# The first norm in three groups of tiles, and a new order of the turns, modulation products and first projection blocks

**Profiler page.** The page is one execution under the profiler, slowest core; times in us unless marked ns, Lnnn a source line. Parts: engine busy times, 40 slices in busy tenths (PEclk is TensorE's granted clock), DMA queues, the critical chain, the costliest instruction groups (busy, mean ns, idle before and its releaser), DMA issues.

```text
span 854.1 us, 14510 instructions
## 1 busy us (share of the span) xinstructions
PE 831.7 (97%) x6037; PEld 457.1 (54%) x6037; DVE 492.7 (58%) x1197; ACT 236.9 (28%) x466; POOL 63.1 (7%) x73
## 2 busy tenths in 40 slices
PE   6999999999999998999999999999999999999995
PEld 5798899899898876333333333333333333333322
DVE  3676542859366566476546556456456456465436
ACT  5657543544253335020110110110111011011005
POOL 1000000000000003110010011011011011010033
PEclk9999999999999999999999999999999999999998
DMA  9955625352318938999999999999999999999983
GB/s 327 303 204 195 226 73 197 122 187 87 124 49 346 361 124 305 412 408 430 413 410 428 411 410 430 411 411 429 412 409 423 418 410 421 419 411 412 427 347 156
DMA packets 51045, 275.34 MB, mean 322 GB/s; under 512 B 5226, under 2 KB 14542, under 8 KB 38820
## 3 DMA queue, kind: packets, MB, share of 16 engines
q1 hardware_dynamic: 45484, 255.68, 74.3%
q0 software_dynamic: 3968, 13.83, 5.5%
q10 hardware_dynamic: 1528, 4.90, 1.6%
HBM read 260.90 MB, written 13.57 MB: 321 GB/s over the span
## 4 chain that ended last, share of the span: by engine, by line
PE 92%; DVE 3%; ACT 2%; issue 1%; ACTq 0%; POOL 0%; POOLq 0%; DVEq 0%
PE pair L2360 26%; PE pair L1975 17%; PE pair L2386 13%; PE pair L2337 13%; PE pair L2395 7%; PE pair L2213 5%; PE pair L1915 2%; PE pair L2010 2%; PE pair L2022 1%; PE pair L1954 1%; PE pair L1924 1%; PE pair L2133 1%; PE pair L2145 1%; PE pair L2123 1%; PE pair L2141 1%
## 5 line engine op out<-in xcount | busy, mean ns | idle before, releaser
L2360 PE MATMUL pair<-ring,xT 128*64 128x512 f32 x1024 | 224.1, 594 | 0.5 <-ACT xT L1124 0.5
L2360 PEld LDWEIGHTS pair<-ring,xT 128*64 128x64 f32 x1024 | 71.9, 137 | 142.5 <-issue 141.9
L2337 PE MATMUL pair<-ring,xT 128*32 128x512 f32 x1024 | 113.4, 594 | 0.9 <-DVE xT L1749 0.9
L2386 PE MATMUL pair<-ring,aT 128*64 128x512 f32 x512 | 113.4, 595 | 0.6 <-DVE aT L1754 0.6
L1132 ACT ACTIVATE xT<-xT,mod,scale 128x64 f32<-128x64 f32 x120 | 41.4, 427 | 217.0 <-DVE xT L1754 217.0
L1754 DVE STREAM_TRANSPOSE xT<-xs 32x256 f32<-32x256 f32 x180 | 78.3, 435 | 3.0
L1754 DVE STREAM_TRANSPOSE aT<-act_l 32x128 f32<-32x128 f32 x256 | 77.5, 303 | 4.1
L2386 PEld LDWEIGHTS pair<-ring,aT 128*64 128x64 f32 x512 | 35.8, 137 | 77.6 <-issue 77.6
L1975 PE MATMUL pair<-hT_hi,w_hi 128*128 128x320 f32 x320 | 76.0, 319 | 0.0
L2337 PEld LDWEIGHTS pair<-ring,xT 128*32 128x32 f32 x1024 | 31.9, 110 | 80.0 <-issue 80.0
L1975 PE MATMUL pair<-hT_lo,w_hi 128*128 128x320 f32 x320 | 73.1, 310 | 0.0
(11 more groups left out here) (305 smaller groups left out, 937.8 us busy)
## 6 DMA issues: line engine op xcount, KB each, us to landing
ring<-in_w_up SPq DMA_DIRECT2D x32, 2048.0 KB, 28.6
ring<-in_w_down SPq DMA_DIRECT2D x32, 2048.0 KB, 18.8
ring<-in_w_gate SPq DMA_DIRECT2D x31, 2048.0 KB, 24.2
p1w<-in_w_mod SPq DMA_DIRECT2D x8, 2048.0 KB, 8.1
p1w<-in_w_in SPq DMA_DIRECT2D x5, 2048.0 KB, 8.0
p1w<-in_w_mod SPq DMA_DIRECT2D x7, 1024.0 KB, 11.4
x_sb<-in_x_sample SPq DMA_DIRECT2D x8, 512.0 KB, 5.8
p1w<-in_w_out SPq DMA_DIRECT2D x2, 2048.0 KB, 8.5
```

The costliest lines, as they stand in the source:

```text
L2337: ins = mm(ctx_ps[32 * g:32 * g + 32, :], xt[:, 4 * half + j, CAP_L:96], w[:, j, n * 512:(n + 1) * 512], start=half == 0 and j == 0, stop= ...
L2360: ins = mm(ps[64 * n:64 * n + 64, :], xt[:, kk, 0:CAP_L], w[:, j, n * 512:(n + 1) * 512], start=kk == 0, stop=kk == KC - 1)
L2386: ins = mm(y_ps[0][r:r + 64, :], aT[:, j, 64 * fh:64 * fh + 64], wd[:, j, n * 512:(n + 1) * 512], start=fh == 0 and j == 0, stop=fh == 1 a ...
```

**Timings so far.**

| | before |
|---|---|
| time, median of 3 runs | 858.14 us (857.62 to 879.98) |
| time of the profiled execution | 855.94 us |
| its span | 854.1 us |
| TensorE busy | 831.7 us, 97% |
| VectorE busy | 492.7 us, 58% |
| ScalarE busy | 236.9 us, 28% |
| chain that ended last | TensorE 92%, VectorE 3%, ScalarE 2% |

**Computes.**

```python
mod = silu(cond) @ w_mod + b_mod          # shift1, scale1, gate1, shift2, scale2, gate2; one row for each kind of token
h   = x * rsqrt(mean(x * x) + EPS) * g_norm1 * (1 + scale1) + shift1
p   = h @ w_in                            # q, k, v and the other projections
...                                       # convolution, gated linear attention, w_out
x   = x + gate1 * m
...                                       # second norm, router, 16 experts of width 1024, last norm
```

**Change tried.** The root and the scaling of the tiles are done in three groups (tile 0; tiles 1 and 2; tiles 3 and 4), with the parameter copy of VectorE ahead of the third. TensorE turns tile 0 right behind the first filler products, then the parameters, and tiles 1 and 2 ahead of `mod0a`. Seven filler products are dropped (24 before, 17 after). Behind the turns, `mod2b` follows the blocks of row 0 of `q0` and `q1`, and the later modulation products and turns are also moved behind projection blocks. ScalarE's order of tile copies is changed to suit; its order behind `mod_row("0b")` stays.

```diff
-    jobs = ["prm", "xT0", "mod0a", "xT1", "mod2a", "xT2", "modT0a", "xT3", "modT2a", "xT4", "mod0b", "mod2b"]
+    jobs = ["xT0", "prm", "xT1", "xT2", "mod0a", "xT3", "mod2a", "modT0a", "xT4", "modT2a", "mod0b", "mod2b"]
...
                 square_sum(t)
-            act.wait_ge(ss_ready, NT)
-            a.activation(rms[:, 2, :], rms[:, 0, :], ACT.Sqrt, bias=eps_col[:, 0:1]).then_inc(root_ready, 1)
+                if t % 2 == 0:
+                    group = slice(max(t - 1, 0), t + 1)
+                    act.wait_ge(ss_ready, t + 1)
+                    a.activation(rms[:, 2, group], rms[:, 0, group], ACT.Sqrt, bias=eps_col[:, 0:1]).then_inc(root_ready, 1)
...
             tile_low(0)
+            tile_low(1)
+            tile_low(2)
             mod_row("0a")
-            tile_low(1)
+            tile_low(3)
             mod_row("2a")
             split_hi("qk0", 0)
-            tile_low(2)
+            tile_low(4)
             split_hi("qk0", 1)
-            tile_low(3)
             split_hi("qk0", 2)
-            tile_low(4)
             mod_row("0b")
...
-            pp = result(dve, "prm")
-            v.tensor_copy(param[:, 0:R_ALL], pp[:, 0:R_ALL]).then_inc(param_ready, 1)
-
...
-            dve.wait_ge(root_ready, 1)
-            inverse_of(rms, slice(0, NT), EPS)
-            for t in range(NT):
-                v.tensor_scalar(xn[:, t, :], x_sb[:, t, :], rms[:, 5, t:t + 1], None, ALU.mult).then_inc(xr_ready, 1)
+            for group, (lo, hi) in enumerate(((0, 1), (1, 3), (3, NT))):
+                if group == 2:
+                    pp = result(dve, "prm")
+                    v.tensor_copy(param[:, 0:R_ALL], pp[:, 0:R_ALL]).then_inc(param_ready, 1)
+                dve.wait_ge(root_ready, group + 1)
+                inverse_of(rms, slice(lo, hi), EPS)
+                for t in range(lo, hi):
+                    v.tensor_scalar(xn[:, t, :], x_sb[:, t, :], rms[:, 5, t:t + 1], None, ALU.mult).then_inc(xr_ready, 1)
...
-            identity_products(pairs[PAIR["mod0a"]], 8)
+            identity_products(pairs[PAIR["xT0"]], 8)
+            turn_rows("xT0", 1, xn[:, 0])
             turn_params()
-            identity_products(pairs[PAIR["mod0a"]], 10)
-            turn_rows("xT0", 1, xn[:, 0])
+            identity_products(pairs[PAIR["xT1"]], 4)
+            turn_rows("xT1", 2, xn[:, 1])
+            turn_rows("xT2", 3, xn[:, 2])
             mod_products("0a")
-            turn_rows("xT1", 2, xn[:, 1])
+            turn_rows("xT3", 4, xn[:, 3])
             mod_products("2a")
-            turn_rows("xT2", 3, xn[:, 2])
             mod_turn("0a")
-            turn_rows("xT3", 4, xn[:, 3])
+            turn_rows("xT4", 5, xn[:, 4])
             mod_turn("2a")
-            turn_rows("xT4", 5, xn[:, 4])
             mod_products("0b")
             opened = {"q0": claim(pe, "q0")}
             identity_products(opened["q0"], 5)
-            mod_products("2b")
-            identity_products(opened["q0"], 1)
-            opened["q1"], opened["k0"] = claim(pe, "q1"), claim(pe, "k0")
+            opened["q1"] = claim(pe, "q1")
...
             opened_rows("q0", 0)
             opened_rows("q1", 0)
+            mod_products("2b")
+            opened["k0"] = claim(pe, "k0")
             mod_turn("0b")
             opened_rows("k0", 0)
             mod_turn("2b")
-            opened_rows("q0", 1)
-            opened_rows("q1", 1)
+            for name in OPENED:
+                opened_rows(name, 1)
             mod_products("1a")
-            opened_rows("k0", 1)
+            opened_rows("q0", 2)
+            opened_rows("q1", 2)
             mod_products("3a")
-            opened_rows("q0", 2)
+            opened_rows("k0", 2)
             mod_turn("1a")
-            opened_rows("q1", 2)
+            opened_rows("q0", 3)
             mod_turn("3a")
-            opened_rows("k0", 2)
-            opened_rows("q0", 3)
             opened_rows("q1", 3)
+            opened_rows("k0", 3)
             mod_products("1b")
-            opened_rows("k0", 3)
+            opened_rows("q0", 4)
+            opened_rows("q1", 4)
             mod_products("3b")
-            opened_rows("q0", 4)
             mod_turn("1b")
-            opened_rows("q1", 4)
+            opened_rows("k0", 4)
             mod_turn("3b")
-            opened_rows("k0", 4)
```

More of the change, by code:

```diff
@@ L1638, in _ @@
                     high_chunks(t)
-                dve.wait_ge(root_ready, t + 2)
+                dve.wait_ge(root_ready, t + 4)
                 inverse_of(rms, slice(t, t + 1), EPS)
```

**Effect.** Slower: a run takes 0.75% more time than it did.

| | before | changed |
|---|---|---|
| time, median of 7 runs each | 857.62 us | 863.31 us (861.38 to 865.67) |
| ratio to before, 95% interval | | 1.0075 (1.006 to 1.0089) |
| time of the profiled execution | 855.94 us | 864.45 us |
| its span | 854.1 us | 862.7 us |
| TensorE busy | 831.7 us | 831.5 us |

A forecast was written before the change was run, and what follows sets the result against it. TensorE was taken as the bound, at 97% of the span. Head -1.0, row 1 +2.5 less about 0.5 slack, then +0.8, +0.9 and +0.5 made +3.2 us, taken as 2.9: 861.0 us, range 856.5 to 864.5.

The forecast's parts named there:

- mod2b out of its free time: Behind q0 and q1 of row 0, mod2b ends near 27.6 us instead of 25.0, delaying row 1: +2.5 us less 0.5.
- 0.5 us of slack: At row 1: about 0.5 us of the 2.5 us delay was expected not to cost TensorE time.
- The head's gain: Before mod0b: tile 0 turns during the slow first products, xT1 starts near 14.4 us; saves about 1.0 us.
- The row 1 term: Row 1 ready near 30.8 us instead of 28.3, so TensorE waits: +2.5 us less about 0.5 of slack.
- the 0.3 us at the end for overlap: End of the sum: +3.2 us lowered to 2.9, as some terms may overlap.
- The later quarters: Waits before row 4 (0.8 us) and row 6 (0.9 us), plus 0.5 us for a turn right behind its product.
- The clock, named as the strongest other way: The 2 us gap before row 0 slows TensorE for some 5 us, giving 866 us; no separate chance given.

The follow-up runs named there:

- the new head alone: Changed kernel with the order of before behind mod0b, keeping only the norm in three groups, early turns and shorter filler: 858.43 us, ratio 1.0008.

**Why the prediction was right in direction and too small in size.**

The main cause of the slowdown is that mod2b's sixteen products were moved from the idle time ahead of row 0 to behind two of row 0's blocks. From the start of mod0b's products to the start of the tail products, behind the last block of `q0`, `q1` and `k0`, the kernel took 31.45 us before and 37.38 us with the change, 5.93 us more. With mod2b's products alone put back, 3.30 us of this are gone (ratio to before 1.0018 instead of 1.0075); put alone into the kernel before, it costs 3.31 us (ratio 1.0035).

**The direction and the place were right.** The prediction of 861.0 us, range 856.5 to 864.5, held the measured 863.31 us. It said that TensorE sets the pace and that new idle time would exceed the saving. TensorE got 7.4 us of new waits before 60 us, 5.9 of them behind mod0b. But it forecast 2.9 us more and 5.7 us were measured, so it had half of the size, and the measured time lies near the upper end of the range.

**mod2b out of its free time: mechanism right, size short.** The prediction reasoned that ScalarE copies mod2b's row ahead of modulating row 1, so that row 1 comes 3.1 us after that copy starts, near 30.8 us. It came 31.85 - 28.75 = 3.1 us after the copy, but at 31.85 us. With the copy moved behind row 1, and four filler products more ahead of row 0, so that the clock stayed up, row 1's blocks started at 30.40 instead of 32.24 us and the stretch shrank by 1.70 us. The Trainium skill, Trainium Architecture — The Big Picture, section "Inside one NeuronCore", says that each engine has its own instruction stream and meets the others only through semaphores; the trace agrees, ScalarE idled 4.07 us before a copy although row 1 asked nothing of it. The term was put at 2.5 less 0.5 us of slack, 2.0 us; measured alone it was 3.3 us. The slack was not there: TensorE did not start row 1 when it was ready, at 31.85 us, but 0.39 us later, since mod2b's turn ahead of it waited for VectorE to empty a PSUM pair behind row 1's low part.

**The head's gain: the step that failed.** The prediction gave the early turn of tile 0 a saving of 1.0 us. The turns did begin early: those of tiles 1 and 2 start where before that of tile 0 was still to come. But mod0b starts as before. The timeline of before, and then that of the changed kernel:

```profile
14.52 1.04 PE L1954 MATMUL pair<-ident,xn 128*128 128x128 f32 x8
...
21.72 1.07 PE L1915 MATMUL pair<-p1w,silu_c 128*32 128x256 f32 x16
```

```profile
13.52 1.91 PE L1957 MATMUL pair<-ident,xn 128*128 128x128 f32 x16
...
21.60 1.07 PE L1918 MATMUL pair<-p1w,silu_c 128*32 128x256 f32 x16
```

Row 0 came at 25.68 us, 0.8 us after the forecast 24.9. The prediction looked when TensorE could do the turns and not when the other engines would have emptied the PSUM pairs: mod0a waits 0.50 us and mod2a's turn 1.00 us for VectorE's copies. With the new head alone the kernel took 858.43 us, ratio 1.0008 with an interval of 0.9992 to 1.0024. A later attempt to free the second wait, with the copy of tile 3 ahead of mod0a's sum in VectorE's order, shortened it only from 1.00 to 0.72 us, for VectorE was itself held 2.84 us by ScalarE.

**The sum counted that gain twice.** The row 1 term already started from a row 0 that came half a microsecond earlier, and the head's 1.0 us was then taken off again. The miss can be followed to the end on the two timelines: row 1 started 32.24 - 28.67 = 3.57 us later instead of 2.0 us, of which the late row 0 is 0.8 us and the missing slack most of the rest. With the head's 1.0 us not taken off a second time, nor the 0.3 us at the end for overlap, 2.9 + 1.6 + 1.0 + 0.3 makes 5.8 us, what the tail products are late.

**The later quarters: right in sum.** The waits before row 4 and row 6 and for a turn right behind its product were put at 0.8, 0.9 and 0.5 us, 2.2 us together. In the changed kernel they are 0.71, 0.84 and 0.60 us, and the difference between the two kernels that differ in this part and in one filler product is 2.22 us.

**The clock, named as the strongest other way.** The prediction said that a 2 us gap might put TensorE back to its slow rate, with a time of 866 us. The gap before row 0 was 1.30 us and the granted clock stayed at 1.00 in the profile of the changed kernel. In the profile of the kernel with the copy moved it was 1.29 us and the clock fell to 0.50, and from row 0 to mod2b's products TensorE took 3.38 us (29.18 - 25.80) instead of 1.93 us. So the danger was real, at some 1.5 us and not 5, but it does not carry the measured difference: the 5.8 us at the tail products came at a granted clock of 1.00.

**What to carry to other kernels.**

A piece of work that runs in idle time of the engine that sets the pace can cost nothing where it stands and much elsewhere, as mod2b's products did (3.3 us for 1.0 us of work). Before moving it, look at who reads its result, and at what stands behind that read in the reader's fixed program, needed by it or not. When a result is produced earlier, follow the buffer it is written to as far as the engine that empties it: here the gain ended at the first copy that had not moved with it. In a sum of terms, take every later term from the same clock as the first, or a gain is counted twice.

**What the runs showed of the hardware.**

Near equal gaps of TensorE had different outcomes: 1.30 us before row 0 in the changed kernel, and 1.32 us with mod2b's products moved in the kernel before, left the granted clock at 1.00; 1.29 us at the same place, with the copy of mod2b's row behind row 1, was followed by 0.50 for about 3 us. The Trainium skill, TensorE: Matmul & The Clock Gate, section "What's actually happening", calls the number of slow products at a kernel's start variable from run to run; these three gaps show the like in the midst of a kernel.

One gather late in the kernel decides over a few microseconds of the span. In the profile of before TensorE waited 0.44 us for the gathered tokens, and eight expert products took 1.94 us; in that of the changed kernel it waited 1.40 us and they took 2.98 us; with the new head alone it was 1.70 and 3.68 us, at a clock of 0.50. In all eight profiles, the granted clock fell to 0.50 behind the five waits of 1.14 to 1.72 us and stayed at 1.00 behind the three of 0.22 to 0.96 us. A single pair of profiles would have put these microseconds down to the change.
